# Decode of the experts' choice over 28 step slots per token half instead of 16, gates begun later and at shorter steps

## The diff under test

A table `DEC_AT` gives the step of each group of the decode, counted from the half's first: 28 steps a half instead of 16. The second half begins at step 40 instead of 28. Group 10, the indices, moves from step 22 to 36. The transposes of the two halves move from 25 and 41 to 37 and 65, the last operation (group 14) from 26 and 42 to 39 and 67. `GATE0` follows: the first gate is at step 70, and with 3.3 steps a gate instead of 4.0 the last is at 155. `OI` has one buffer; a gate now waits until the gate before has read it (`g_og`). The gates of ranges 1 and 2 keep their steps and get the same wait.

```
--- before.py
+++ after.py
@@ -1099,7 +1099,13 @@
     TKN = 36
     SP_IX = 8
     DEC0 = TK0 + 8 * TKP + 2
-    DECP = 16
+    DECP = 28
+    DEC_AT = {0: 0, 1: 4, 2: 7, 3: 9, 4: 12, 5: 14, 6: 17, 7: 19, 8: 21, 9: 23, 10: 24, 13: 25, 14: 27}
+    DEC_STEP = {at: d for d, at in DEC_AT.items()}
+
+    def dec_step(n, s):
+
+        return DEC_STEP.get(s - (DEC0 + DECP * n), -1)
     ND = 28
 
     def pairs(a):
@@ -1121,7 +1127,7 @@
                                  start=True, stop=True)
                 m.then_inc(S("tk_sc"), 1)
         for n in range(2):
-            if s - (DEC0 + DECP * n) == 13:
+            if dec_step(n, s) == 13:
                 e.wait_ge(S("dec"), ND * n + ND)
                 if n == 0:
                     e.wait_ge(S("tk_cp"), 15)
@@ -1146,7 +1152,7 @@
                     e.wait_ge(S("tk"), TKN * (h - 1) + 20)
                 e.copy(sc[tb][:, :, :].rearrange("p a b -> p (a b)"), bank[4 + tb][:, 0:T]).then_inc(S("tk_cp"), 1)
         for n, tb in enumerate((1, 0)):
-            d = s - (DEC0 + DECP * n)
+            d = dec_step(n, s)
             if d == 8:
                 e.wait_ge(S("dec"), ND * n + 25)
                 e.activation(fl[6][:, :], fl[6][:, :], ACT.Exp).then_inc(S("d_exp"), 1)
@@ -1298,7 +1304,7 @@
 
 
     GATE0 = [DEC0 + 2 * DECP + 2 - 4 * 16, 1, 1]
-    GATE_STEP = [4.0, 5.6, 5.4]
+    GATE_STEP = [3.3, 5.6, 5.4]
     NG = -(-TD // TG)
 
     def gate_at(r, s):
@@ -1318,6 +1324,8 @@
             if k == 0:
                 e.wait_ge(S("sel"), 2)
                 e.wait_ge(S("choice_const"), 48)
+            if k:
+                e.wait_ge(S("g_og"), 2 * k)
             e.tensor_tensor(OI[:, 0:w, 0:wi].rearrange("p t (a b) -> p t a b", b=2),
                             sel_ij[:, 0, ts, :].unsqueeze(2).to_broadcast(twos),
                             ioh[:, i0 - odd:i0 - odd + wi].rearrange("p (a b) -> p a b", b=2).unsqueeze(1)
```

## What the kernel has to compute

```
q = (x @ w_q).reshape(B, S, PEER_HEADS, 2, PEER_HALF)
s = jnp.einsum('bshpk,hpnk->bshpn', q, sub_keys)          # 128 scores on each of two sides
top_s, top_i = lax.top_k(s, 16)
cand_s = top_s[..., 0, :, None] + top_s[..., 1, None, :]  # sums of pairs
best_s, pos = lax.top_k(cand_s, 16)
ids = take(top_i[0] * 128 + top_i[1], pos)                # expert = 128 * i + j
g = softmax(best_s)
u = expert_u[ids];  act = gelu(x . u) * g                 # for each token, its own 128 experts
out = act . expert_v[ids]
```

## The kernel as it stood

| | |
|---|---|
| median of 3 runs | 2907.25 us (2906.49 to 2909.09) |
| the profiled execution | 2910.8 us, span 2909.3 us |
| TensorE busy | 98% of the span, granted clock 0.998 of 2.4 GHz |
| VectorE, ScalarE, GpSimd busy | 71%, 54%, 18% |
| DMA | mean 225 GB/s |

### Its profile

The page is one execution under the profiler, slowest core; times in us unless marked ns, Lnnn a source line. Parts: engine busy times, 40 slices in busy tenths (PEclk is TensorE's granted clock), DMA queues, the critical chain, the costliest instruction groups (busy, mean ns, idle before and its releaser), DMA issues.

```text
span 2909.3 us, 45317 instructions
## 1 busy us (share of the span) xinstructions
PE 2860.1 (98%) x18442; PEld 2625.9 (90%) x18442; DVE 2071.0 (71%) x3151; ACT 1565.3 (54%) x2319; POOL 516.8 (18%) x348
## 2 busy tenths in 40 slices
PE   9999999999999999999999999999999999999998
PEld 8888888888888888899898899999999999999897
DVE  5566566666666445666689878888778987778886
ACT  4467755555555444577444556444556444556444
POOL 0011101111111000033120000443011342101631
PEclk9999999999999999999999999999999999999999
DMA  7544455555556554645664556898767898677894
GB/s 264 178 155 145 147 187 189 189 189 189 188 190 222 195 188 161 219 169 172 222 203 158 213 197 216 317 360 327 240 228 245 327 347 314 232 247 262 320 338 152
DMA packets 105658, 654.52 MB, mean 225 GB/s; under 512 B 12526, under 2 KB 13806, under 8 KB 37870
## 3 DMA queue, kind: packets, MB, share of 16 engines
q1 hardware_dynamic: 80684, 561.44, 55.1%
q0 software_dynamic: 24768, 90.19, 8.6%
HBM read 646.29 MB, written 4.19 MB: 224 GB/s over the span
## 4 chain that ended last, share of the span: by engine, by line
PE 79%; DVE 11%; DMA 5%; ACT 3%; issue 2%; SPq 0%; ACTq 0%; DVEq 0%
PE ps L314 26%; PE ps L317 13%; PE ps L1444 7%; PE ps L339 6%; PE ps L341 6%; PE ps L340 6%; DMA ring<-in_u_rows_dram,idx 4%; DVE loR L286 4%; PE ps L1447 4%; PE ps L329 3%; PE ps L328 3%; PE ps L330 3%; DVE ring L1507 2%; ACT hiR L278 1%; DVE hl L1426 1%
## 5 line engine op out<-in xcount | busy, mean ns | idle before, releaser
L286 DVE TENSOR_TENSOR loR<-raw,hiR 128x1024 fp32r<-128x1024 f32 x1017 | 1258.2, 1243 | 714.2 <-ACT hiR L278 711.2
L278 ACT CAST hiR<-raw 128x1024 fp32r<-128x1024 f32 x1026 | 1070.6, 1050 | 786.2 <-PE ps L317 251.3
L314 PE MATMUL ps<-XA,hiR 128*128 128x428 f32 (+1 forms) x3936 | 1241.0, 384 | 11.8 <-DVE loR L286 10.9
L317 PE MATMUL ps<-XA,loR 128*128 128x214 f32 (+1 forms) x3936 | 912.4, 271 | 0.0
L317 PEld LDWEIGHTS ps<-XA,loR 128*128 128x128 f32 x3936 | 746.6, 190 | 83.5
L314 PEld LDWEIGHTS ps<-XA,hiR 128*128 128x128 f32 x3936 | 674.0, 188 | 29.8 <-DVE loR L286 7.4
L1444 PE MATMUL ps<-hl,hiR 128*128 128x428 f32 x2048 | 583.7, 366 | 13.9 <-DVE loR L286 13.8
L1447 PEld LDWEIGHTS ps<-hl,loR 128*128 128x128 f32 x2048 | 386.0, 188 | 16.4
L1447 PE MATMUL ps<-hl,loR 128*128 128x214 f32 x2048 | 383.4, 268 | 0.0
L1444 PEld LDWEIGHTS ps<-hl,hiR 128*128 128x128 f32 x2048 | 310.8, 192 | 17.9 <-issue 10.9
L1486 POOL DMA_INDIRECT ring<-in_u_rows_dram,idx x86 | 135.9, 1580 | 622.7 <-DVE ring L1507 546.3
(11 more groups left out here) (309 smaller groups left out, 3333.9 us busy)
## 6 DMA issues: line engine op xcount, KB each, us to landing
raw<-in_u_dram SPq DMA_DIRECT2D x128, 1024.0 KB, 5.0
raw<-in_v_dram SPq DMA_DIRECT2D x128, 1024.0 KB, 7.3
raw<-in_w_up_dram SPq DMA_DIRECT2D x86, 1024.0 KB, 4.8
raw<-in_w_down_dram SPq DMA_DIRECT2D x43, 1024.0 KB, 4.8
raw<-in_w_in_qk_dram SPq DMA_DIRECT2D x32, 1024.0 KB, 4.9
raw<-in_w_out_dram SPq DMA_DIRECT2D x32, 1024.0 KB, 5.0
raw<-in_w_in_dram SPq DMA_DIRECT2D x24, 1024.0 KB, 4.9
raw<-in_w_in_v_dram SPq DMA_DIRECT2D x16, 1024.0 KB, 4.9
```

Of the source, the lines that this page charges most:

```text
L278: e.copy(hiR[:, r:r + 2, :], raw[n % NR][:, q:q + 2, :]).then_inc(S("hi"), 1)
L286: e.tensor_tensor(loR[:, r:r + 2, :], raw[n % NR][:, q:q + 2, :], hiR[:, r:r + 2, :].bitcast(F32), ALU.subtract).then_inc(S("lo_pool" if p ...
L314: m = e.matmul(both, hi[:, j * 128:(j + 1) * 128], X.hl[:, :, k, 0:nt], start=(first and n == 0), stop=(last and n == 7), skip_group_check ...
L317: m = e.matmul(dst[:, 0:nt], lo[:, j * 128:(j + 1) * 128], X.h[:, k, 0:nt], start=False, stop=(last and n == 7), skip_group_check=True)
```

## A guess before measuring

TensorE bounds the kernel but stops for VectorE's decode in range 0's U phase. Lost 13.1 us, less 0.9, 0.6 and 1.0 that stay, gives 10.6 us back: median 2907.25 becomes 2896.7 us, range 2893.5 to 2902.0.

## On the chip

Faster: a run takes 0.5% less time than it did.

The changed kernel took 2892.18 us (median of 6 runs, 2890.56 to 2893.65) against 2908.16 us of the kernel before beside it: ratio 0.995, 95% interval 0.994 to 0.9961, so 11 to 17 us faster. Run again with other runs of the kernel before, it took 2893.64 against 2905.58, ratio 0.9958 (0.9944 to 0.9973). The direction and the place were right, the size was too small.

A forecast was written before the change was run, and what follows sets the result against it.

The forecast's parts named there:

- The place and the mechanism: U phase of range 0: TensorE stops ten times for VectorE's low halves; decode groups exceed 0.58 us room a step.
- The loss in the phase: U phase of range 0: 239.2 us against 226.1 without stops, so 13.1 us lost, the most the change can win.
- What stays: Losses left in range 0's U phase: 0.9 first stop, 0.6 transposes, 1.0 late tiles.
- The stop at step 18: First half's start, VectorE late from top-k with group 0 ahead: one stop of 0.7 us, 0.9 with restart.
- the transposes: Both halves, now two steps behind group 9 instead of four: TensorE may wait, bounds 0 and 0.8 each, 0.6 taken.
- late tiles: Tile 13 fetched 4.7 us late behind index loads, landing 1618.0, needed by 1620.0: bounds 0 and 5 us, 1.0 taken.
- ScalarE's exponential: In the decode, with two table loads: same work, covered by ScalarE's idle time, no cost.
- Starvation: Rival: tiles 13 to 18 land 3 us later, TensorE stops some 5 us at steps 52 to 65; 2901; chance 0.15.
- VectorE's split beside a gather: Rival in the second half's decode: GpSimd's gathers hold VectorE; gain 7 to 8, 2900; chance 0.05.
- the groups overrun: Rival in the decode: smaller VectorE lead, each half keeps two stops of a microsecond; gain 7 to 8, 2900; chance 0.06.
- the gates cost nothing: Gates every 3.3 steps, 4.55 us: VectorE keeps 1.17 us idle a period, so later gates and new wait stay hidden.
- nothing was given back in V: Rival: the 13 us return as gather waits in range 0's V phase; gain 0 to 2, 2906; chance 0.08.

The follow-up runs named there:

- the second half by itself: Changed kernel with the first half's groups again one step apart, only the second half spread: 2900.25 us against 2905.76 of the kernel before, ratio 0.9981.
- the tighter spacing: Changed kernel with each half's decode groups over 22 steps instead of 28: 2895.77 us against 2893.64 of the changed kernel.
- the held-back loads: Changed kernel, SyncE's seven index loads waiting also for second-half group 0: all of it 2897.6 us; its first six operations 2899.43 us, 5.8 above the changed kernel.
- the gates alone: Kernel before with only the gates moved (step 70, 3.3 steps apart) and the new wait: 2905.61 us against 2905.76, ratio 0.9997.

## Looking back

### Why the prediction was right, and where it was too small

**The place and the mechanism** hold: ten stops in the decode, room of 0.58 us a step against the groups' cost, the second half by itself 6.0 us and the first the 6.2 that are left.

**The loss in the phase** was sized 13.1 us from a clean phase of 226.1. By the estimate above the clean phase is 225.9 and 13.3 were lost; that term was right within 0.2.

**What stays** was sized 2.5 us and is 1.0. The stop at step 18 came as forecast: 0.77 us recorded where 0.7 was worked out, 1.0 with its restart where 0.9 was. The step that failed is the sum's two estimates without a row: 0.6 for the transposes and 1.0 for late tiles. Both were taken from inside their bounds and both came out at their lower end, nothing; together they are the 1.6 us by which the gain in the phase, 12.25, exceeds the 10.6. As the run with group 0 in two parts shows, stop and transposes were also no two separate terms: without the stop its 1.0 us is lost behind it.

**ScalarE's exponential** was put at nothing, since ScalarE is idle for half of these stretches. That share did not cover it: with its table load it stands in ScalarE's order ahead of the next rounding, and VectorE stood 1.91 us behind it on the way to group 9. So it was in part luck that the split of step 36 ended at 1605.8, where the forecast had 1605.9 from VectorE's costs alone. In the changed kernel the transposes were just not held by it (group 9 ends at 1604.65, they begin at 1604.79); with the tighter spacing they waited 1.49 us for a group 9 that had stood 1.82 us behind it. This is read from rows; no run moves the exponential.

**Tiles.** The moments were right within 0.3 us (1607.02, 1612.56) and the limit within 0.2 (1619.8 measured, 1620.0 forecast). One sum of the forecast does not come out: 12.1 us from 1612.8 end at 1624.9, and what the rest up to 1626.5 is it does not say. Shown by the held-back loads: past the limit the stop is one for one (1.83 us for 1.8, 3.21 for 3.4), and the loss is more: 2.8 us for the first, 6.0 for the second, where TensorE ran at half clock behind the stop. Starvation was a real rival with 2.4 us between it and the kernel; my 1.0 hedged between the two where the worked landings said none.

**The rest of the measured gain**, 16.0 against 12.25, is no effect of the change that any run here shows: the gates alone change nothing, and the later phases' lengths overlap. It made the first median fall out of the range. That the kernel before was some 2 us slower in that set than in the later ones is a difference between sets of runs, its cause open.

**The other rivals** are refuted: VectorE's split beside a gather took 1.22 us, so the contention that the Trainium skill names (GPSIMD Engine Reference, Key points) does not show here; the groups overrun in one stop, at step 18, and not twice in each half; the gates cost nothing; nothing was given back in V.

### What to carry to other kernels

Cost hand-placed work on a helping engine by its room: what a step leaves after the pipeline's own share, times the steps to the next piece. Where that is short, spread the pieces; the stops of the bound engine then come back, here 12.25 of about 13.3 us. Look at every engine in the loop for a long piece in its order, not at its share of idle time. Before a producer is moved later, look at who stands behind its consumer in a queue: the index loads held all weights, and 5.8 us more of delay cost 6.0.

### What was not expected of the hardware

TensorE's clock. In three of four profiles of the kernel before, it stood at half for 3.4 or 6.8 us inside the first cluster of stops (from about 1582 to 1583 us, behind the 2.2 us stop); the U phase took 239.2 us with it and without it, since TensorE was waiting for VectorE anyway (its recorded waits were 8.1 to 9.3 us in these three profiles and 10.6 in the one without). One stretch of such a profile (the kernel before, second profile; clock 0.57):

```profile
1582.00:1586.00 4.00, 3.91 (x17) 3.43 (x15) 3.90 (x9) 3.00 (x5) 0.00 (x0) 0.57 0.74 262
```

Where nothing else held TensorE, the same fall cost time: 2.8 us beyond the 3.2 us stop of the held-back loads, 1.0 to 1.3 beyond the 3.45 us stop in range 2 (that phase and the tail took 4.5 to 4.8 us more than in the other three profiles). So a stop's length is the lower end of its price.
